# A two-block transformer kernel on one core: the last expert's rows go to the tokens by selection products, and the first selection uses rows without their norm

**Trace summary.** The page is one execution under the profiler, slowest core; times in us unless marked ns, Lnnn a source line. Parts: engine busy times, 40 slices in busy tenths (PEclk is TensorE's granted clock), DMA queues, the critical chain, the costliest instruction groups (busy, mean ns, idle before and its releaser), DMA issues.

```text
span 1787.1 us, 26233 instructions
## 1 busy us (share of the span) xinstructions
PE 1704.0 (95%) x10076; PEld 1509.3 (84%) x10076; DVE 1424.9 (80%) x1409; ACT 1145.4 (64%) x1143; POOL 148.4 (8%) x137
## 2 busy tenths in 40 slices
PE   7899999998799998979999999999999999999994
PEld 6888999998799998877888888888888888888883
DVE  7896788857666656758888888888888888888886
ACT  5325577753344444647787787787877877878774
POOL 5000255410010001010000000000000000000000
PEclk9999999999899999999999999999999999999997
DMA  8334496594345557139999999999999999999994
GB/s 310 105 140 172 159 396 265 197 248 173 106 178 189 181 197 218 48 141 367 382 369 389 368 373 389 368 379 379 360 403 367 361 397 374 368 380 366 395 384 152
DMA packets 75037, 513.47 MB, mean 287 GB/s; under 512 B 7984, under 2 KB 8368, under 8 KB 16720
## 3 DMA queue, kind: packets, MB, share of 16 engines
q1 hardware_dynamic: 68688, 487.65, 71.4%
q0 software_dynamic: 6272, 24.76, 4.9%
HBM read 488.26 MB, written 24.12 MB: 287 GB/s over the span
## 4 chain that ended last, share of the span: by engine, by line
PE 87%; DVE 6%; ACT 3%; issue 1%; POOL 1%; DMA 1%; DVEq 0%; POOLq 0%; SPq 0%; ACTq 0%
PE psum L711 27%; PE psum L713 26%; PE psum L712 26%; PE psum L762 3%; DVE wlo L1516 2%; PE psum L1078 1%; ACT whi L1144 1%; DVE acc L1599 0%; PE psum L1049 0%; PE psum L953 0%; PE psum L840 0%; PE psum L861 0%; PE psum L801 0%; POOL ang L613 0%; DMA yrow<-expert_outs,idx 0%
## 5 line engine op out<-in xcount | busy, mean ns | idle before, releaser
L1516 DVE TENSOR_TENSOR wlo<-wraw,whi 128x2048 fp32r<-128x2048 f32 (+1 forms) x446 | 1014.5, 2278 | 210.6 <-ACT whi L1454 117.0
L1454 ACT ACTIVATE whi<-wraw 128x2048 fp32r<-128x2048 f32 x336 | 643.4, 1917 | 213.1 <-PE psum L713 213.1
L711 PE MATMUL psum<-whi,xgh 128*128 128x512 f32 x896 | 357.7, 399 | 1.8 <-DVE xgl L1516 1.8
L713 PE MATMUL psum<-whi,xgl 128*128 128x512 f32 x896 | 351.4, 392 | 0.0
L712 PE MATMUL psum<-wlo,xgh 128*128 128x512 f32 x896 | 349.1, 390 | 0.0
L711 PE MATMUL psum<-ah,whi 128*128 128x256 f32 x1064 | 307.3, 289 | 4.3 <-DVE u L1605 1.7
L712 PE MATMUL psum<-al,whi 128*128 128x256 f32 x1064 | 303.9, 286 | 0.0
L713 PE MATMUL psum<-ah,wlo 128*128 128x256 f32 x1064 | 303.6, 285 | 0.0
L1144 ACT ACTIVATE whi<-wraw 128x2048 fp32r<-128x2048 f32 x105 | 200.3, 1910 | 121.5 <-PE psum L713 121.5
L711 PEld LDWEIGHTS psum<-ah,whi 128*128 128x128 f32 x1064 | 207.3, 195 | 5.9 <-DVE wlo L1516 1.9
L712 PEld LDWEIGHTS psum<-al,whi 128*128 128x128 f32 x1064 | 207.1, 195 | 0.4
(11 more groups left out here) (329 smaller groups left out, 2095.6 us busy)
## 6 DMA issues: line engine op xcount, KB each, us to landing
wraw<-weights SPq DMA_DIRECT2D x454, 1024.0 KB, 6.9
expert_rows<-zeros POOLq DMA_DIRECT2D x1, 8704.0 KB, 43.6
expert_outs<-ysb SPq DMA_DIRECT2D x9, 512.0 KB, 9.1
expert_outs<-zeros POOLq DMA_DIRECT2D x1, 4096.0 KB, 59.8
xgt<-expert_rows SPq DMA_DIRECT2D x8, 512.0 KB, 8.7
bias_rows<-ttab POOLq DMA_DIRECT2D x1, 3072.0 KB, 37.4
btab<-bias_rows POOLq DMA_DIRECT2D x2, 768.0 KB, 10.4
xres<-x SPq DMA_DIRECT2D x1, 1024.0 KB, 5.2
```

The source lines that it names most:

```text
L711: nc.tensor.matmul(out, lh, rh, start=start, stop=False)
L713: return nc.tensor.matmul(out, ll, rh, start=False, stop=stop)
L1454: sc.activation(whi[:, (GS + j) % NS, :], wraw[:, g % NW, :], ACT.Copy).then_inc(hi_done, 1)
L1516: return ve.tensor_tensor(dst, value, hi.bitcast(f32), SUB)
```

**Timings so far.**

- median of 3 runs: 1789.27 us (1789.26 to 1790.92)
- the profiled execution: 1788.94 us, span 1787.1 us
- mean granted TensorE clock: 0.981 of full speed
- TensorE matmul busy: 1704.0 us (95%)
- VectorE busy: 1424.9 us (80%)
- ScalarE busy: 1145.4 us (64%)
- GpSimd busy: 148.4 us (8%)
- chain that ended last, by engine: PE 87%, DVE 6%, ACT 3%, issue 1%, POOL 1%, DMA 1%
- TensorE busy, 792 to 798 us (6.00 us): 1.28 us, granted clock 0.71
- TensorE busy, 798 to 805 us (7.00 us): 5.20 us, granted clock 0.76
- TensorE busy, 1740 to 1762 us (22.00 us): 22.00 us, granted clock 1.00; VectorE 19.46 us
- TensorE busy, 1762 to 1787 us (25.00 us): 0.73 us, granted clock 0.61

**Task.**

```python
def rmsnorm(x, g):
    y = xf * lax.rsqrt(jnp.mean(xf * xf, axis=-1, keepdims=True) + RMS_EPS)
    return y * g
...
def moe_swiglu(h, w_router, w_gate, w_up, w_down):      # 8 experts, width 3584, top 2
    logits = (h @ w_router).astype(jnp.float32)
    top_vals, top_idx = lax.top_k(logits, TOP_K)
    top_w = jax.nn.softmax(top_vals, axis=-1)
    combine = jnp.einsum('bsk,bske->bse', top_w, jax.nn.one_hot(top_idx, N_EXPERTS, ...))
    out = jnp.zeros_like(h)
    for e in range(N_EXPERTS):
        out = out + combine[..., e:e + 1] * swiglu(h, w_gate[e], w_up[e], w_down[e])
    return out
...
            h = rmsnorm(x, od_norm_ffn[i])
            x = x + moe_swiglu(h, od_router[i], od_exp_gate[i], od_exp_up[i], od_exp_down[i])
    return rmsnorm(x, final_norm)
```

**Change tried.** First selection: the rows in `htm` are now the residual times the gain, without the token's factor `rtm`; the factor sits in the selection matrix instead, and the first half of the rows is made while the projection before is still running. Six products of ones and the identity stand ahead of the selection products. GpSimd multiplies the rows that go to the DRAM table (`hrow`), which now also hold the token's number, twice, and its eight expert weights. The weights are computed after the first expert's inputs instead of before.

End: rows of the last expert are no longer stored. The four gathers wait only for the store of the expert before the last, and the last expert's part of the table holds zeros. GpSimd builds two selection matrices (`last`, times the token's weight) from the loaded token numbers; four products with `ysb` put the last expert's result to the tokens. VectorE adds the gathered rows for the first 128 tokens, GpSimd for the second 128 (a multiply and an add per gather). The final norm is done per half, and the square root's table is loaded ahead of the last result.

```diff
+DW = D + 2 + NE
...
+        hrow = place("hrow", [P, 2, DW], f32, 56 * KB)
...
@@ sync
-                sp.wait_ge(y_out, 2 * NE + 2)
-                sp.dma_start(rows_out[NE * P:(NE + 1) * P, :], ysb[:]).then_inc(y_last, 16)
+                sp.dma_start(slot[:], rows_in[NE * P:(NE + 1) * P, D:DW]).then_inc(slot_loaded, 16)
+                sp.wait_ge(y_stored, NE * 16 + 16)
+            sp.sem_inc(rows_ready, 1)
...
@@ gpsimd
-            pool.dma_start(rows_in[P:, :].rearrange("(b p) d -> p b d", p=P),
+            pool.dma_start(rows_in[P:, D:DW].rearrange("(b p) d -> p b d", p=P),
+                           zeros[:, 0:DW - D].rearrange("p (a d) -> p a d", a=1).broadcast_to([P, 2 * NE + 1, DW - D])
+                           ).then_inc(rows_zeroed, 16)
+            pool.dma_start(rows_in[P:, 0:D].rearrange("(b p) d -> p b d", p=P),
                            zeros[:].rearrange("p (a d) -> p a d", a=1).broadcast_to([P, 2 * NE + 1, D])
                            ).then_inc(rows_zeroed, 16)
...
-            pool.wait_ge(idx_ready, 1)
+            pool.wait_ge(rtm_ready, 1)
+            nc.gpsimd.tensor_copy(hrow[:, :, D:D + 2], con[:, CC["token"]:CC["token"] + 4].rearrange("p (t c) -> p t c", t=2))
+            pool.wait_ge(h_first, 2)
             for t in range(2):
                 pool.wait_ge(h_rows, t + 1)
+                nc.gpsimd.tensor_scalar(hrow[:, t, 0:D], htm[:, t, :], rtm[:, t:t + 1], None, MUL).then_inc(rows_scaled, 1)
+            pool.wait_ge(rows_scaled, 2)
+            pool.wait_ge(idx_ready, 1)
+            pool.wait_ge(comb_ready, 1)
+            for t in range(2):
                 for r in range(2):
                     i = 2 * t + r
                     pool.indirect_dma_start(out=rows_in, out_offset=bass.IndirectOffsetOnAxis(ap=idx[:, i:i + 1], axis=0),
-                                            in_=htm[:, t, :], in_offset=None).then_inc(dispatched, 16)
+                                            in_=hrow[:, t, :], in_offset=None).then_inc(dispatched, 16)
             pool.wait_ge(dispatched, 64)
-            pool.wait_ge(y_last, 16)
-            for t in range(2):
+            pool.wait_ge(rows_ready, 1)
+            for t in (1, 0):
...
+            pool.wait_ge(slot_loaded, 16)
+            for t in range(2):
+                nc.gpsimd.tensor_scalar(last[:, t, :], rows0, slot[:, t:t + 1], slot[:, 2 + NE - 1:2 + NE],
+                                        ALU.is_equal, MUL).then_inc(last_ready, 1)
+            for r, src in enumerate((yrow1, yrow2)):
+                pool.wait_ge(row_back[2 + r], 16)
+                nc.gpsimd.tensor_scalar(src[:, 1, :], src[:, 1, :], wrow[:, 2 * r + 1:2 * r + 2], None, MUL
+                                        ).then_inc(pool_added, 1)
+                pool.wait_ge(pool_added, 2 * r + 1)
+                nc.gpsimd.tensor_tensor(xtm[:, 1, :], xtm[:, 1, :], src[:, 1, :], ADD).then_inc(pool_added, 1)
+                pool.wait_ge(pool_added, 2 * r + 2)
...
@@ tensor
-            pe.wait_ge(sel_ready, 1)
-            pe.wait_ge(h_rows, 2)
+            for _ in range(6):
+                nc.tensor.matmul(bank[0][:, 0:P], ones[:], ident, start=True, stop=True)
+            pe.wait_ge(h_first, 2)
+            pe.wait_ge(sel_ready, 2)
             for half, b in ((0, 7), (1, 1)):
+                if half:
+                    pe.wait_ge(h_rows, 2)
...
+                pe.wait_ge(y_out, 2 * NE + 2)
+            for t in range(2):
+                pe.wait_ge(last_ready, t + 1)
+                for n in range(2):
+                    mm = nc.tensor.matmul(bank[2 * t + n], last[:, t, :], ysb[:, n * 512:(n + 1) * 512], start=True, stop=True)
+                mm.then_inc(picked, 1)
...
@@ scalar
+                sc.activation(tabled[:], ident[:, 0:1], ACT.Sqrt)
                 results(NE)
             for t in range(2):
-                act.wait_ge(added, 2 * t + 2)
+                act.wait_ge(added, t + 1)
                 sc.activation(junk[:] if t == 0 else outb[:, 1, :], xtm[:, t, :], ACT.Square,
                               accum_out=rs[:, 8 + t:9 + t]).then_inc(fin_sq, 1)
-            act.wait_ge(fin_var, 1)
-            sc.activation(rs[:, 12:14], rs[:, 10:12], ACT.Sqrt).then_inc(fin_std, 1)
+                act.wait_ge(fin_var, t + 1)
+                sc.activation(rs[:, 12 + t:13 + t], rs[:, 10 + t:11 + t], ACT.Sqrt).then_inc(fin_std, 1)
...
@@ vector
+                if i == KD - 3:
+                    v.wait_ge(gains_loaded, 32)
+                    for t in range(2):
+                        v.wait_ge(xtm_out, t + 1)
+                        ve.tensor_tensor(htm[:, t, 0:512], xtm[:, t, 0:512], mgain[:, 0:512], MUL).then_inc(h_first, 1)
...
+            def gained(t):
+
+                v.wait_ge(xtm_sq, 3 + t)
+                ve.tensor_tensor(htm[:, t, 512:1024], bank[4 + t], mgain[:, 512:1024], MUL).then_inc(h_rows, 1)
...
+            gained(0)
             v.wait_ge(xtm_sq, 4)
...
+            v.wait_ge(tok_std, 1)
+            link(ve.reciprocal(rtm[:], rs[:, 12:14]))
+            v.sem_inc(rtm_ready, 1)
+            for t in range(2):
+                ve.tensor_scalar(sel0[:, t, :], rows0, row[:, t, 0:1], rtm[:, t:t + 1], ALU.is_equal, MUL).then_inc(sel_ready, 1)
+            gained(1)
...
-            v.wait_ge(gains_loaded, 32)
-            ve.tensor_scalar(sel0[:, 0, :], rows0, row[:, 0, 0:1], None, ALU.is_equal)
-            ve.tensor_scalar(sel0[:, 1, :], rows0, row[:, 1, 0:1], None, ALU.is_equal).then_inc(sel_ready, 1)
-            v.wait_ge(tok_std, 1)
-            link(ve.reciprocal(rtm[:], rs[:, 12:14]))
-            v.wait_ge(gains_loaded, 32)
-            for t, b in enumerate((4, 5)):
-                v.wait_ge(xtm_out, t + 1)
-                ve.scalar_tensor_tensor(htm[:, t, 0:512], xtm[:, t, 0:512], rtm[:, t:t + 1], mgain[:, 0:512], MUL, MUL)
-                ve.scalar_tensor_tensor(htm[:, t, 512:1024], bank[b], rtm[:, t:t + 1], mgain[:, 512:1024], MUL, MUL
-                                        ).then_inc(h_rows, 1)
...
             inputs_lo(0)
+            weights()
...
-            for t in range(2):
-                for r, src in enumerate((yrow1, yrow2)):
-                    v.wait_ge(row_back[2 * t + r], 16)
-                    if r:
-                        v.wait_ge(added, 2 * t + 1)
-                    ve.scalar_tensor_tensor(xtm[:, t, :], src[:, t, :], wrow[:, 2 * r + t:2 * r + t + 1], xtm[:, t, :],
-                                            MUL, ADD).then_inc(added, 1)
-            v.wait_ge(fin_sq, 2)
-            ve.tensor_scalar(rs[:, 10:12], rs[:, 8:10], 1.0 / D, EPS, MUL, ADD).then_inc(fin_var, 1)
-            v.wait_ge(fin_std, 1)
-            ve.reciprocal(rs[:, 14:16], rs[:, 12:14]).then_inc(fin_rstd, 1)
-            v.wait_ge(fin_rstd, 1)
+            for r, src in enumerate((yrow1, yrow2)):
+                v.wait_ge(row_back[r], 16)
+                link(ve.scalar_tensor_tensor(xtm[:, 0, :], src[:, 0, :], wrow[:, 2 * r:2 * r + 1], xtm[:, 0, :], MUL, ADD))
             v.wait_ge(gains_loaded, 32)
-            for t in range(2):
+
+            def whole_row(t):
+
+                v.wait_ge(picked, t + 1)
+                row_ = xtm[:, t, :].rearrange("p (n c) -> p n c", n=2)
+                ve.tensor_tensor(row_, psum[:, 2 * t:2 * t + 2, :], row_, ADD).then_inc(added, 1)
...
+            whole_row(0)
+            v.wait_ge(pool_added, 4)
+            whole_row(1)
+            spread_of(0)
+            row_result(0)
+            spread_of(1)
+            row_result(1)
```

More of the change, by code:

```diff
@@ L257 @@
 NPARAM = _at
-CONSTS = [("ident", P), ("before", P), ("first_row", 2 * NE), ("jless", 64), ("inv_freq", 1), ("sign", 1)]
+CONSTS = [("ident", P), ("before", P), ("first_row", 2 * NE), ("jless", 64), ("inv_freq", 1), ("sign", 1),
+          ("token", 4)]
 CC = {}
@@ L399, in program @@
         htm = place("htm", [P, 2, D], f32, 16 * KB)
-        xtm = place("xtm", [P, 2, D], f32, 24 * KB)
-        mgain = place("mgain", [P, D + P], f32, 64 * KB)
+        xtm = place("xtm", [P, 2, D], f32, 24 * KB + 128)
+        mgain = place("mgain", [P, D + P], f32, 64 * KB + 128)
+        hrow = place("hrow", [P, 2, DW], f32, 56 * KB)
         fgain = place("fgain", [P, D], f32, 36 * KB)
@@ L409, in program @@
         selm = place("selm", [P, 2, NE], f32, 46 * KB + 256)
-        comb = place("comb", [P, 2, NE], f32, 46 * KB + 320)
+        comb = hrow[:, :, D + 2:D + 2 + NE]
         row = place("row", [P, 2, NE], f32, 46 * KB + 384)
@@ L418, in program @@
         tabled = place("tabled", [P, 1], f32, 46 * KB + 832)
-        sel0 = place("sel0", [P, 2, P], f32, 32 * KB)
+        sel0 = place("sel0", [P, 2, P], f32, 32 * KB + 256)
+        last = place("last", [P, 2, P], f32, 33 * KB + 256)
+        slot = place("slot", [P, 2 + NE], f32, 34 * KB + 256)
         cmp1 = place("cmp1", [P, 2, NE, NE], f32, 47 * KB)
@@ L480, in program @@
         tok_var, tok_std, h_rows = sem("tok_var"), sem("tok_std"), sem("h_rows")
```

(92 more changed lines are left out.)

**Effect.** Change in run time: -0.23%.

| | before | after |
|---|---|---|
| median | 1789.82 us | 1785.92 us (1783.85 to 1788.5) |
| ratio, 95% interval | | 0.9977 (0.9971 to 0.9984) |
| the profiled execution's span | 1787.1 us | 1782.3 us |
| TensorE busy | 1704.0 us | 1714.6 us |
| GpSimd busy | 148.4 us | 173.4 us |

What follows compares the result with a forecast made beforehand. The prediction took TensorE to bound the expert loop, unchanged, with gains only at its two ends: 7 us in the tail plus 3 us in the selection, 1789.3 - 10 = 1779.3 us, range 1775.5 to 1784.5.

Steps and rivals of the forecast that it cites:

- the rest of the end: After the last expert product: tail 10 to 11 us shorter if nothing else got in the way, GpSimd's delay not counted.
- Store and gathers leave the path: Tail: store and gathers go; four products (2 to 3 us) and a 1.3 us add replace them; 10 to 11 us shorter.
- GpSimd gives back 4 us: Tail: GpSimd's two multiplies and two adds, 9 us together, finish at 1769 to 1774 instead of 1765, losing about 4 us.
- the forecast's latest case: Tail: the late limit of GpSimd's sum, 1774 us in an expected 1769 to 1774 us.
- Selection 3 us: First selection, ahead of the experts: TensorE starts its selection products 3 us earlier; gain 3 us, at most 4.5.
- The sum: Whole kernel: 7 us from the tail plus 3 us from the selection, 10 us gained.
- The strongest way to the other side: Last granules: GpSimd holds VectorE back, TensorE waits for wlo, GpSimd's sum comes last; 5 us lost against 3 gained, 1791 us.

Runs made afterwards that it cites:

- the end part alone: The change's new end with the old first selection, VectorE writing normalized rows straight into the table rows, against the kernel before: 1787.17 us, ratio 0.9982.
- the selection part alone: The change's new first selection with the old end, the larger table kept, against the kernel before: 1788.11 us, ratio 0.9991.

**Why the prediction was wrong.**

**The main cause.** The change made the kernel 3.9 us faster (0.9977 of before, 0.9971 to 0.9984) instead of 10 us. Its end gained little because GpSimd's share of the last sum, a multiply and an add for each of two gathers, became the end of the chain: with its two multiplies and two adds given to VectorE, and nothing else changed, the kernel took 1779.79 us (0.9947, 0.9934 to 0.9961), and the stretch from the last expert product to the end fell from 21.53 to 15.95 us; before the change it was 24.40 us. The forecast had this wait and a price for it, so the surprise lies in sizes. By the traces three of its terms were off: the rest of the end won 8.5 us instead of 10 to 11, GpSimd took back 5.6 us instead of 4, and the selection brought about 0.5 us instead of 3.

**Store and gathers leave the path: right, but worth less.** In the chain of waits of before, the store (2.93 us) and the landing of the gathers (5.66 us) stood in the last 24 us; afterwards neither does. Without GpSimd's adds the tail is 24.40 - 15.95 = 8.5 us shorter. The forecast had 10 to 11 us: the four products that put the last result to the tokens took 3.70 us even at full clock (forecast 2 to 3). That price was wrong by a count: the trace has two records for each float32 product, so the 5.20 us of the first selection before the change are 16 products of 0.33 us and not 32 of 0.16; scaled to 512 columns, four products come to 5.2 us at that row's clock of 0.76, or 4.0 us at full clock (estimates). And ScalarE copied the last result only 1.8 us after it was done (1762.52 against 1760.76 us), where before it began at once. The square root's table load and its first use stand just ahead of that copy; they ended at 1761.48 us, so they cover at most 0.7 us of the delay, and for the other 1.04 us the profile shows no wait.

**GpSimd gives back 4 us: a step that failed, by its size.** The forecast named the right engine and the right danger. It put the multiply at 1.6 us, the add at 3 us, 9 us together, done at 1774 us at the latest, and 4 us given back. Measured were 2.84, 2.78, 2.84 and 2.34 us, 11.1 us from 1762.95 to 1774.02. And since the experts ended 2.0 us earlier in that execution, 1774.02 is 13.3 us after the last product, where the forecast's latest case was 11.3. By the pair of traces above GpSimd took back 21.53 - 15.95 = 5.6 us. In the faster one of the two the four products of TensorE ran at full clock (3.70 us), in the other mostly at half (6.43 us). That does not explain the slow one: with the end part alone those products also ran at full clock, were done at 1767.8 us, and the stretch was still 21.21 us, with GpSimd last at 1774.5 us. At half clock the variant without GpSimd's adds would have gained some 1.6 us less: its last product would have been done at 1771.1 us, and the add behind it at 1772.3 us instead of 1770.7 (an estimate). Two prices were wrong:

- The multiply. I scaled it from GpSimd instructions of 256 columns at 0.40 us each. Those do two operations with two constants (L606). This one does a single operation, by a column of weights. The profile of before had two of that kind, and one with a single operation and a constant (L607), all of 256 columns:

```profile
L624 POOL TENSOR_SCALAR sinb<-ropet,con 128x256 f32<-128x256 f32 x1 | 1.0, 979 | 0.1
L604 POOL TENSOR_SCALAR ang<-ang,con 128x256 f32<-128x256 f32 x1 | 0.9, 936 | 0.1
L607 POOL TENSOR_SCALAR ang<-ang 128x256 f32<-128x256 f32 x1 | 0.9, 856 | 0.1
L606 POOL TENSOR_SCALAR ang<-ang 128x256 f32<-128x256 f32 x1 | 0.4, 406 | 0.1
```

  Against the 0.41 us row the single operation costs twice as much even with a constant (0.86 us), and the column adds only about 0.1 us. Four times the column rows is 3.7 to 3.9 us, above the measured 2.84. In the second multiply (1768.76 to 1771.60 us) VectorE was idle from 1769.13 us on, so this is the price of the instruction itself and not of waiting.
- The start. The two small selection matrices of GpSimd took 3.44 us together (0.81 and 2.64); VectorE's wlo ran from 1760.00 to 1762.29 us beside the second. The forecast had no term for them. They held the first multiply back until 1762.95 us, which is 2.2 us after the last expert product.

The Trainium skill, page "SBUF — State Buffer", section "Who interferes with whom", states that the one port pair that VectorE and GpSimd share is locked exclusively, and that a VectorE instruction with two SBUF inputs contends with a GpSimd instruction that reads SBUF. The second selection matrix agrees with it: it started beside wlo, which has two such inputs, and ended 0.7 us after wlo did. VectorE was held too, but only in part: beside GpSimd's multiply its first add took 2.17 us instead of 1.28, and ended 0.7 us before that multiply did; its second add took 1.28 us. The Trainium skill, page "GPSIMD Engine Reference", section 4.1, calls GpSimd's one-input operations roughly line-rate. The trace does not agree for a multiply by a column: 2.84 us for 1024 columns, more than the 2.34 us of the two-input add.

**Selection 3 us: the other step that failed, worth 0.5 us by the traces.** The forecast had TensorE's selection products start 3 us earlier. With the whole change they started 7.06 us after the router's logits, 0.9 us earlier than before (7.99 us) and 1.9 us earlier than with the old selection beside the new end (9.00 us). In all profiles with the new selection as the change has it the experts began 13.9 us after the logits. With the end part alone (old selection) it was 16.15 us, so the earlier start is 2.2 us; in the profile of before it was 14.98 us, with the small products that count the experts' rows at full clock and 1.0 us shorter. Two things were missing in the forecast. First, GpSimd's multiplies of the rows for the table (5.75 us, side by side with VectorE's steps) stretched the second selection matrix from 0.34 to 1.14 us and delayed the next wlo, behind which the inputs' low parts stand; with the multiplies moved later the experts began 0.97 us sooner after the logits, but lost 1.3 us some 35 us on, where weights came late; the kernel took 1784.87 us (0.9973, 0.9963 to 0.9984), not clear of the change itself. Second, TensorE finished its selection products early and then stood idle for 2.4 us; the granted clock was 0.50 from 804 to 806 us, and the first eight groups of expert products took 7.23 us instead of 5.60. With eight extra products in that idle time they took 5.60 us again, and the kernel 1783.64 us (0.9967, 0.9955 to 0.9979), which overlaps with the change's own interval. So of 2.2 us some 0.5 us remain by the traces: from the logits to the last expert product it took 972.95 us with the end part alone and 972.45 us with the whole change. Beside the profile of before (972.33 us) nothing remains; its clock stayed full through the small counting products, and whether the change made it fall earlier was not tried. The time with the selection part alone, 1788.11 us (0.9991 of before, 0.9982 to 1.0), holds this within its interval.

The Trainium skill, page "TensorE: Matmul & The Clock Gate", section "What's actually happening", states that the slow clock is the default and that activity releases it. The traces agree: from 804 to 806 us the granted clock was 0.50 where TensorE had stood idle for 2.4 us, and 1.00 where eight extra products filled that stretch.

**The sum.** The end 24.40 - 21.53 = 2.9 us and the selection about 0.5 us make 3.4 us; measured are 3.9 us, and with the end part alone 3.2 us (1.6 to 4.8). What is left over cannot be told from scatter: the profiles of the change and its variants reach the logits anywhere from 788.2 to 790.5 us.

**The strongest way to the other side: did not come.** The forecast feared that GpSimd's long instructions would hold VectorE and so make TensorE wait for wlo in the last granules; they did not. From 1748 to 1761 us TensorE was busy 12.76 of 13.00 us, and idle only after its last expert product at 1760.76 us.

**Open.** In all four profiles with the new selection as the change has it the clock fell just after the experts began; whether it does so in every execution cannot be read from the times. Why ScalarE's copy came 1.8 us late was not tried. Nor was why SyncE, after a branch at 1745.2 us, issued its next transfer only at 1750.41 us; it waited for nothing that the profile shows, and GpSimd's gathers could start only after it. GpSimd might have begun its last work sooner without this stretch of 5.16 us; how much that would give at the end was not tried.

**What to carry to other kernels.**

Work given to a slower engine "for free" has to be priced by a row of the same form of instruction (a single operation by a constant took 0.86 us and by a column 0.94 to 0.98 us, but two operations with two constants 0.41 us), and laid out in time from when its inputs are there to when its result is needed. Here the four instructions of GpSimd (11 us) replaced two of VectorE (2.6 us) and cost 5.6 us of the 8.5 us that the rest of the end had won. Before a row's time is divided by its count, compare that count with the loop in the code: a float32 product stands in the trace twice. And where TensorE gets its work done early and then waits, the gain can shrink to what a fallen clock leaves of it: look at the windows behind the idle stretch, not only at the start of the next product.

**What the runs showed of the hardware that I had not expected.**

- GpSimd, 1024 columns of float32: a multiply by a column took 2.84 us each of the eight times at the end of four profiles, beside VectorE or not; an add of two tiles took 2.34 us alone and 2.78 us beside VectorE.
- Two GpSimd selection matrices of 128 columns took 3.44 us, the first 0.81 us and the second, beside VectorE's wlo, 2.64 us.
- Three gathers that GpSimd started while VectorE made wlo took 1.76, 2.02 and 1.99 us, each ending 0.8 to 0.9 us after a wlo had ended; one that it started in a gap between two wlo's took 0.95 us. Before the change, with VectorE mostly idle, all four took 0.94 to 0.98 us.
- In the trace a float32 product of TensorE is two records: 6, 8 and 14 products of ones stand there as 12, 16 and 28.
- A stretch of 2.4 us without work on TensorE was followed, 1.3 us into the experts, by a granted clock of 0.50; the same stretch filled with products of no use was not.
